# Two groups of expert value rows moved from TensorE matmuls to VectorE multiply-adds

## The edit

Of each 128 V rows of a tile, those of groups 3 and 5 (numbers 48 to 63 and 80 to 95, all in the slots of the second build) are no longer multiplied by TensorE. VectorE adds each with one `scalar_tensor_tensor`, weight times row plus residual, to the residual tile in SBUF, in the slot in which the pair stood, behind that slot's one-hots; each add waits for the one before it. ScalarE writes no diagonals for these 32 rows, the gathers take the experts unturned, the weights are written by one instruction in place of three, and the ring places of these rows are freed by VectorE.

```diff
+    BY_DVE = (3, 5)
+    V_OF, DIAG_OF, PAIR_OF, ADD_OF = {}, {}, {}, {}
     for m, slot in enumerate(V_SLOT):
         V_OF.setdefault(slot + V_AHEAD, []).append(m)
+        if m // TOPK in BY_DVE:
+            ADD_OF.setdefault(slot, []).append(m)
+            continue
...
+        def pairs_to(m):
+            return sum(k // TOPK not in BY_DVE for k in range(m + 1)) // 2
+
         def wait_used(eng, m):
-            eng.wait_ge(v_used, m // 2 + 1)
+            if m // TOPK in BY_DVE:
+                eng.wait_ge(v_added, sum(k // TOPK in BY_DVE for k in range(m + 1)))
+            else:
+                eng.wait_ge(v_used, pairs_to(m | 1))
...
-                    own = idx_turned[:, g, e // 2:e // 2 + 1] if e % 2 else idx2[:, g, e:e + 1]
+                    turn = e % 2 and g not in BY_DVE
+                    own = idx_turned[:, g, e // 2:e // 2 + 1] if turn else idx2[:, g, e:e + 1]
...
-                pe.wait_ge(diag_rdy, m + 2)
+                pe.wait_ge(diag_rdy, 2 * pairs_to(m + 1))
...
                     dve.wait_ge(gl_done, n + 7)
-                    if h == 0:
+                    if g - HG in BY_DVE:
+                        dve.scalar_tensor_tensor(out=wgt[:, g - HG, :], in0=gl[:, 3, :], scalar=gate_r[:, g % 2:g % 2 + 1],
+                                                 in1=gl[:, 2, :], op0=ALU.mult, op1=ALU.mult).then_inc(wgt_rdy, 1)
+                    elif h == 0:
...
+            def add_row(m):
+                g, e = m // TOPK, m % TOPK
+                if e == 0:
+                    dve.wait_ge(wgt_rdy, HG + g + 1)
+                wait_row(dve, m)
+                if added[0]:
+                    dve.wait_ge(v_added, added[0])
+                hh = hbuf[:, HT + g // PH, :]
+                dve.scalar_tensor_tensor(out=hh, in0=v_row(m), scalar=wgt[:, g, e:e + 1], in1=hh, op0=ALU.mult,
+                                         op1=ALU.add).then_inc(v_added, 1)
+                added[0] += 1
...
                     if CH_SLOT[ch] == tau:
                         one_hots(ch)
+                for m in ADD_OF.get(tau, []):
+                    add_row(m)
```

More of the change, by code:

```diff
@@ L174, in build_trunk @@
     FIN_SLOT = {2: HSTEPS + 225}
-    V_OF, DIAG_OF, PAIR_OF = {}, {}, {}
+    BY_DVE = (3, 5)
+    V_OF, DIAG_OF, PAIR_OF, ADD_OF = {}, {}, {}, {}
     for m, slot in enumerate(V_SLOT):
         V_OF.setdefault(slot + V_AHEAD, []).append(m)
+        if m // TOPK in BY_DVE:
+            ADD_OF.setdefault(slot, []).append(m)
+            continue
         DIAG_OF.setdefault(slot + (DIAG_BEHIND if slot >= STEPS - 16 else -DIAG_AHEAD), []).append(m)
@@ L363, in build_trunk @@
         v_used = sem("v_used")
+        v_added = sem("v_added")
         d_used = sem("d_used")
@@ L741, in expert_pair @@
                             o = (r + turn) % P
-                            mm = pe.matmul(ps[o:o + 64, 2 * (r // 64) + c, :], diag[r:r + 64, k % DRING, :],
+                            mm = pe.matmul(ps[o:o + 64, 2 * (r // 64) + c, :], diag[r:r + 64, (2 * pairs_to(m + 1) - 2 + k - m) % DRING, :],
                                            v_row(k)[r:r + 64, BANK * c:BANK * (c + 1)],
@@ L960, in diagonal @@
                     act.wait_ge(iotas, 3)
-                if m >= DRING:
-                    act.wait_ge(v_used, (m - DRING) // 2 + 1)
-                act.activation(diag[:, m % DRING, :], ident64[:, :], ACT.Copy,
+                n = 2 * pairs_to(m | 1) - 2 + m % 2
+                if n >= DRING:
+                    act.wait_ge(v_used, (n - DRING) // 2 + 1)
+                act.activation(diag[:, n % DRING, :], ident64[:, :], ACT.Copy,
                                scale=wgt[:, g, e:e + 1]).then_inc(diag_rdy, 1)
@@ L1305, in add_experts @@
             def add_experts(i):
-                dve.wait_ge(v_used, HSTEPS // 4 * (i + 1))
+                dve.wait_ge(v_used, pairs_to(P * (i + 1) - 1))
                 hh = hbuf[:, HT + i, :]
@@ L1312, in add_experts @@
                                       ALU.add).then_inc(hadd, 1)
+            added = [0]
+            def add_row(m):
[9 more added lines that the diff above has]
+                added[0] += 1
             def add_dense(part):
```

## The computation

```python
def peer_ffn(xn, w_query, sub_keys, expert_u, expert_v):
    ...
    def chunk_fn(args):
        xb, ib, gb = args                      # tokens, chosen experts, softmax gates
        u = expert_u[ib]
        act = jax.nn.gelu(jnp.einsum('ced,cd->ce', u, xb))
        return jnp.einsum('ce,ced->cd', gb * act, expert_v[ib])
...
h = h + peer_ffn(xn, peer_w_query[l], peer_sub_keys[l], peer_u[l], peer_v[l])
```

## The kernel as it stood

| | |
|---|---|
| median of 3 runs | 2147.69 us (2146.46 to 2149.18) |
| the profiled execution's own time | 2151.2 us |
| its span in the profile | 2149.5 us |
| busy: TensorE (PE) | 1988.3 us, 93% |
| busy: VectorE (DVE) | 1205.0 us, 56% |
| busy: GpSimd (POOL) | 899.2 us, 42% |
| busy: ScalarE (ACT) | 426.7 us, 20% |
| DMA, mean over the span | 285 GB/s |

### One profiled run, no edit

One profiled execution on the slowest core, in us unless ns is written; L12 is line 12 of the kernel. 1 busy time (PEld: TensorE's weight loads), 2 busy tenths in 40 slices (PEclk: granted clock), 3 DMA queues, 4 the chain that ended last, 5 costly groups with the idle time before them and its releaser, 6 DMA issues.

```text
span 2149.5 us, 24042 instructions
## 1 busy us (share of the span) xinstructions
PE 1988.3 (93%) x9031; PEld 1293.8 (60%) x9031; DVE 1205.0 (56%) x3046; ACT 426.7 (20%) x979; POOL 899.2 (42%) x785
## 2 busy tenths in 40 slices
PE   8999999999979999999888478899998989999998
PEld 7578886855865888886657476544444553333332
DVE  0023100011975889886757999978768785443321
ACT  2133210111201444211111122200002331111112
POOL 0000000000664444543424746575556777666543
PEclk9999999999989999999999757899999999999999
DMA  7423344433899687998968967799999999999997
GB/s 234 147 68 109 118 156 138 156 104 112 315 377 334 229 274 263 312 377 317 312 210 284 347 204 259 244 410 409 409 409 346 370 358 392 410 409 409 409 392 284
DMA packets 252440, 613.48 MB, mean 285 GB/s; under 512 B 18676, under 2 KB 121124, under 8 KB 252324
## 3 DMA queue, kind: packets, MB, share of 16 engines
q0 software_dynamic: 110592, 402.70, 50.3%
q1 hardware_dynamic: 141120, 208.17, 27.7%
q10 hardware_dynamic: 612, 1.07, 0.2%
HBM read 609.77 MB, written 2.10 MB: 285 GB/s over the span
## 4 chain that ended last, share of the span: by engine, by line
PE 71%; DVE 19%; DMA 3%; POOL 2%; ACT 2%; issue 2%; SPq 0%; POOLq 0%; DVEq 0%; ACTq 0%
PE ps L568 26%; PE ps L779 21%; PE ps L580 9%; DVE u_rows L1239 8%; PE ps L742 8%; POOL v_rows L542 2%; DVE hot_a L1293 2%; PE ps L769 2%; DMA v_rows<-in_peer_v_dram,idx_turned 1%; PE ps L605 1%; DVE hot_b L1301 1%; DVE hot_b L1296 1%; DMA wring<-in_w_branch_conv_dram 1%; PE ps L591 1%; PE ps L714 1%
## 5 line engine op out<-in xcount | busy, mean ns | idle before, releaser
L528 POOL DMA_INDIRECT u_rows<-in_peer_u_dram,idx x512 | 608.0, 1188 | 1070.6 <-DVE idx L1226 547.0
L1239 DVE CUSTOM_DVE_ANT_0 u_rows<-u_rows,xn 128x1024 f32<-128x1024 f32 x512 | 619.9, 1219 | 175.7 <-DMA u_rows<-in_peer_u_dram,idx 173.4
L568 PE MATMUL ps<-xT,wring 128*128 128x256 f32 x2560 | 576.5, 386 | 8.3 <-DVE xT L1033 3.8
L568 PEld LDWEIGHTS ps<-xT,wring 128*128 128x128 f32 x2560 | 491.7, 194 | 77.1 <-DVE xT L1033 3.7
L779 PE MATMUL ps<-d_rows,gates 128*128 128x512 f32 x1024 | 455.7, 599 | 0.0
L779 PEld LDWEIGHTS ps<-d_rows,gates 128*128 128x128 f32 x1024 | 190.1, 190 | 265.4 <-issue 265.4
L742 PE MATMUL ps<-v_rows,diag 64*64 64x512 f32 x1928 | 246.7, 629 | 20.8 <-DMA v_rows<-in_peer_v_dram,idx_turned 16.8
L769 PEld LDWEIGHTS ps<-hot_b,hot_a 128*128 128x128 f32 x1024 | 148.3, 231 | 66.1 <-DVE hot_b L1301 39.4
L542 POOL DMA_INDIRECT v_rows<-in_peer_v_dram,idx x121 | 139.4, 1152 | 115.2 <-PE ps L742 91.3
L769 PE MATMUL ps<-hot_b,hot_a 128*128 128x64 f32 x1024 | 157.0, 320 | 29.3 <-DVE hot_b L1301 29.1
L742 PEld LDWEIGHTS ps<-v_rows,diag 64*64 64x64 f32 x1928 | 68.8, 138 | 156.9 <-issue 132.8
(11 more groups left out here) (171 smaller groups left out, 1776.3 us busy)
## 6 DMA issues: line engine op xcount, KB each, us to landing
wring<-in_w_in_dram SPq DMA_DIRECT2D x128, 512.0 KB, 5.9
d_rows<-in_peer_v_dram SPq DMA_DIRECT2D x128, 512.0 KB
wring<-in_peer_w_query_dram SPq DMA_DIRECT2D x32, 512.0 KB, 6.8
wring<-in_w_branch_conv_dram SPq DMA_DIRECT2D x16, 512.0 KB, 5.1
wring<-in_w_branch_attn_dram SPq DMA_DIRECT2D x16, 512.0 KB, 4.7
wring<-in_w_out_dram SPq DMA_DIRECT2D x16, 512.0 KB, 4.8
wring<-in_xattn_wq_dram SPq DMA_DIRECT2D x16, 512.0 KB, 4.6
wring<-in_xattn_wo_dram SPq DMA_DIRECT2D x16, 512.0 KB, 5.8
```

The costliest lines, as they stand in the source:

```text
L528: pool.indirect_dma_start(out=u_rows[:, n % URING, :], out_offset=None, in_=peer_u[0], in_offset=bass.IndirectOffsetOnAxis(ap=experts_of(g ...
L568: mm = pe.matmul(bank(job)[:, 0:HN], w[:, k % 4, P * b:P * (b + 1)], act[:, k, :], start=(k == 0), stop=(k == KT - 1))
L1239: dve.tensor_tensor_reduce(out=u, in0=u, in1=(xn2 if h else xn1)[:, i, :], scale=1.0, scalar=0.0, op0=ALU.mult, op1=ALU.add, accum_out=dot ...
```

## A guess before measuring

No engine was alone the bound of the 167 us second gate build; with the adds VectorE's work, about 173 us, would exceed it. 25 - 4 + 6 = 27 us slower gave 2175 us, between 2156 and 2200.

## Measured

Change in run time: +1.0%.

The changed kernel takes 2172.66 us (median of 10 runs, 2168.34 to 2181.73) against 2152.77 us for the kernel before (2146.46 to 2157.03, 10 runs, the three of the page before among them). The ratio is 1.010, 95% interval 1.0082 to 1.0119: about 20 us slower. The profiled spans differ by 22.4 us (2171.9 against 2149.5). The 32 rows that moved all belong to the first of the second half's two tiles, and they stand in 12 of the 26 slots, in two bursts of six.

A forecast was written before the change was run, and what follows sets the result against it.

The forecast's parts named there:

- VectorE gets 39 us, in series: Second gate build: 32 multiply-adds of 128x1024 added to VectorE, at 1.22 us each, 39 us in series.
- The last one-hots stand behind all the adds, so the second dense stage must start later: End of the second gate build: the second dense stage waits for the last one-hots, which stand behind all the adds.
- Well overlapped, this would cost some 6 us; bunching makes the rest: Second gate build: VectorE's 173 us against 167 us costs some 6 us even perfectly overlapped; bunched adds won't overlap well.
- 25 us lost in the add slots, 4 us given back: Second gate build: about 10 add slots lose 2.5 us each, 25 us; the other slots give back 4 us.
- TensorE's lost clock costs 6 us: Add slots of the second gate build: TensorE, idle for most of them, may lose clock; 6 us put on that.
- The rival: Second gate build waits for TensorE's row matmuls and freed ring places: about 2138 us; chance of faster 0.08.

The follow-up runs named there:

- e1T: Not a run: a buffer in a profile line, read with iota_a by the VectorE instruction that writes hot_a.

## Review

### Why the prediction was right, and where its steps were wrong

The main cause: the 32 adds put 41.0 us of work (1282 ns each) on VectorE, in program order ahead of later one-hots that TensorE needs, and less than half of it fell into time in which VectorE had waited. In the stretch up to the last one-hots VectorE's work grew by 39.2 us, its waits for TensorE shrank by 19.6 us, and the stretch grew by 20.9 us. The kernel became 20 us slower. With 32 extra VectorE instructions of that shape in the same slots, and nothing taken from TensorE, it became 18.0 us slower, and the second build 20.4 us longer, against 23.3 us in the changed kernel; with the real adds cut to 512 and to 16 columns, the loss fell from 20 to 8.9 and 6.8 us.

*VectorE gets 39 us, in series.* Right, a little short: the forecast took 1.22 us from an add of the same shape; the adds take 1.28 us. Where one follows another they stand 1.385 us apart (one begins at 1645.33 us, the next at 1646.71). From the start of each to the start of the next instruction they take 42.1 us in all. Why they stand so far apart is open: extra instructions that also wait for one another, but read no gathered row, stood 1.255 us apart.

*The last one-hots stand behind all the adds, so the second dense stage must start later.* Right. The last chunk's one-hot begins 21.0 us later relative to the first, and the second dense stage 23.3 us later relative to the end of the first. The other 2.3 us come behind the last one-hots; no run isolates them.

*Well overlapped, this would cost some 6 us; bunching makes the rest.* Not borne out. The forecast set 173 us of VectorE work against a stage of 167 us and took all 33 us of idle time as free. With extra VectorE work of this size spread evenly over the build the kernel lost 23.6 us and the build 21.0 us; with the same work bunched, 18.0 and 20.4 us. Spreading saved nothing. Three things were missed. The stretch in which VectorE can delay anything ends with its last one-hots: it is 153.3 us long and held 125.1 us of work, so the floor is about 125 + 39 - 153 = 11 us. And of its idle time, 25.7 us were 11 single waits for TensorE, the longest 4.6 us. Between them VectorE worked with almost no gap, so an extra instruction there moves all of VectorE's later work; evenly spread work still left 11.6 us of those waits unused. And VectorE's work slows another engine: with it spread evenly a gather's issue on GpSimd took 1.35 us in the mean instead of 1.15, and 81% of the chain of waits ran through these issues and the gaps between them. So the runs do not show that bunching as such costs nothing, only that evenly spread work is no cheaper.

*25 us lost in the add slots, 4 us given back.* Two errors that cancel. The adds stand in two bursts. By the starts of the one-hots the first burst lost 14.5 us and the second 17.6 us, 32 us together, and 5.6 and 5.4 us came back behind them: net 21. A burst lost more in part because the adds take 42.1 us with their gaps and not 39; more came back because most of VectorE's waits for TensorE behind each burst vanished (4.65 and 3.36 us before, none after, behind the first).

*TensorE's lost clock costs 6 us.* The fall came, the cost is not shown. In the bursts the granted clock was 0.61 and 0.57 and a chunk took 3.67 us instead of 1.93, but TensorE was waiting for one-hots there, 39.0 us in the stage. With extra VectorE instructions in the add slots and all of TensorE's work kept, the clock was 0.89 instead of 0.76 over the stretch, and the build 20.4 us longer instead of 23.3. Those instructions were also shorter: 38.8 us, from the start of each to the start of the next instruction, against 42.1 us for the adds. That is 3.3 us, more than the 2.9 us between the two builds, so nothing is left over that must be the clock's; no run isolates it.

*The rival: the stage waits for TensorE's row matmuls, so taking some away shortens it.* It gave nothing that shows. With the adds cut to 16 columns, nearly the removal alone, the kernel was still 6.8 us slower than before (3.5 us in the build). TensorE's busy time fell by only 10.7 us for 30 us of removed matmuls: the gate chunks alone took 15.3 us more (64.4 to 79.7 us), at a granted clock of 0.78 instead of 0.98. And the DMA engines stayed 95% busy with the same gathers. What of the 6.8 us is the lower clock, what VectorE's 6 us of remaining extra work and its 4.8 us of waits for rows, and what lies outside the build, stays open.

The number came out right (2175 us forecast, 2172.66 us measured) because the cause was right. That it came out so close is luck: the errors of the terms cancelled. 32 us were lost in the bursts and not 25, 11 us came back and not 4, and the 6 us for the clock did not show.

### What to carry to other kernels

Before work is moved to an engine with idle time, end the stage for that engine at its last instruction that others wait for, and ask of each idle stretch before it whether work placed there would end a wait or push on what follows; an average idle share (here 28 of 153 us) took up only half of 39 us. Ask too which other engine the added work slows. Price the relieved engine as well: if it waits for DMA and one-hots anyway, what is taken from it can return as idle time and as a lower clock, as it did here. And when a forecast splits a cost by cause, as bunching and volume here, spreading the same work evenly is a run that can tell them apart, but only if its chain of waits shows that no other engine has taken over.

### What the runs showed of the hardware

A gather's issue on GpSimd depends on what VectorE runs when it begins. Each issue is counted here with the VectorE instruction that began last before it. In the stretch of the kernel before, 20 issues that began while VectorE was idle took 0.94 us in the mean, and 28 that began under a two-input 128x1024 one-hot took 1.50 us. The less of the one-hot was left, the shorter the issue: 1.98 us with 1.17 us left, 1.30 us with 0.49 us left. 26 of the 28 ended 0.80 to 0.82 us after the one-hot. With one-input maxima as the extra work, 13 issues that began under such a maximum in the evenly spread run and 23 in the bunched one took 0.94 us in the mean.

In the run with two-input extra work spread evenly, GpSimd in order of time:

```profile
1702.26 1.97 POOL L544 DMA_INDIRECT v_rows<-in_peer_v_dram,idx  x1 [0.30 <-issue]
...
1712.15 0.94 POOL L544 DMA_INDIRECT v_rows<-in_peer_v_dram,idx  x1 [0.30 <-issue]
```

and VectorE beside it:

```profile
1702.20 1.22 DVE L1241 CUSTOM_DVE_ANT_0 u_rows<-u_rows,xn 128x1024 f32<-128x1024 f32 x1
...
1714.39 1.23 DVE L1295 TENSOR_TENSOR hot_a<-e1T,iota_a 128x1024 f32<-128x1024 f32 x1 [2.63 <-PE ps L771]
```

The first issue began under a two-input dot product and took 1.97 us; the second fell wholly into 2.63 us of VectorE idle time and took 0.94 us.

The Trainium skill, "SBUF — State Buffer", section "Who interferes with whom", says that a VectorE instruction with two SBUF inputs contends with a GpSimd instruction that reads SBUF, and that on this chip `tensor_reduce` never does. The traces agree: 1.50 us against 0.94 us, and 0.94 us under the maxima. The gathers take their row numbers from a tile in SBUF.
